# Gate products and bias row spread among the first projection units, and an earlier copy of the second unit

## What was changed

TensorE computes the first gate product ahead of unit 1, the second behind it, then unit 2, and the bias row behind unit 2. ScalarE copies the result of unit 1 ahead of the gate's three functions, not behind them. No operation is added or removed.

```diff
             project_first()
 
-            project(1)
-
             pe.wait_ge(lr_ready, 1)
             pe.wait_ge(zeroed, 4)
             pe.wait_ge(gate_in, 16)
-            for t in range(NT):
+
+            def gate_logits(t):
                 mm(bank[4 + t][:, :], gate_lrT[:, P * t:P * (t + 1)], gate_w, start=True, stop=True).then_inc(logit_psum, 1)
+
+            gate_logits(0)
+            project(1)
+            gate_logits(1)
+            project_wide(2, 0)
 
             pe.wait_ge(rel_in_s, 32)
             mm(bank[7][0:4, :], rel_in, bucket_sb, start=True, stop=True).then_inc(bias_row_psum, 1)
-            project_wide(2, 0)
@@
             copy_projection(0)
             high_part(3)
 
+            copy_projection(1)
             for t in range(NT):
                 act.wait_ge(logit_psum, t + 1)
                 fn(log_a[:, t, :], bank[4 + t][:, :], ACT.Abs).then_inc(act_step, 1)
@@
             for t in range(NT):
                 fn(log_a[:, t, :], log_a[:, t, :], ACT.Ln, bias=1.0).then_inc(soft_ready, 1)
-            copy_projection(1)
             high_part(4)
```

## The computation

```python
h = x @ w_in[i]                                    # (256, 3104), split into eight parts
gq, gk, gv, gg, glr, dq, dk, dv = jnp.split(h, IN_OFFSETS, axis=-1)

# gated linear attention: decay gates from the low-rank part glr
logit = jnp.einsum('bsdr,drk->bsdk', lr, w_gate) + b_gate
log_a = jax.nn.log_sigmoid(logit.astype(jnp.float32)) / GATE_NORMALIZER
o_gla = gla_chunked(qh, kh, vh, log_a, ...)        # both directions, cumulative sums of log_a

# differential attention: relative bias from a table of 32 buckets, 4 heads
bias = rel_bias[t5_bucket(kpos[None, :] - qpos[:, None])]
s = jnp.einsum('cbhqd,cbhkd->cbhqk', qb, kh) + bias
p = jax.nn.softmax(s, axis=-1)

mix = jnp.concatenate([o_gla, o_diff], axis=-1) @ w_out_mix[i]
x = layer_norm(ALPHA * x + mix, ...)               # then the experts, then layer 1
```

## Baseline

| what | value |
|---|---|
| three runs, median (lowest to highest) | 1082.78 us (1080.56 to 1083.43) |
| the profiled execution: its time; its span | 1078.87 us; 1077.0 us |
| TensorE busy | 1030.8 us, 96% of the span |
| DMA, mean over the span | 401 GB/s |
| granted clock of TensorE, 23.2 to 26.0, 26.0 to 31.0, 31.0 to 34.0 us | 0.98, 0.67, 1.00 of full |
| last matmul of unit 0; first of unit 1 | starts 16.40 us; 17.09 us |
| last matmul of unit 1 | starts 22.83 us |
| ScalarE: copy of unit 0; `high_part(3)`; the gate's Abs | start 23.22; 23.70; 25.50 us |
| ScalarE: the gate's Ln; copy of unit 1 | start 29.06; 30.12 us, the copy 0.58 us long |
| matmuls of unit 2 follow each other every | 0.43 us at the half clock, 0.23 us at full |
| landing of the two DMAs of the bias rows, after issue | 49.7 us (to memory), 8.1 us (back) |
| first softmax logits on VectorE, which read the bias | start 91.23 us |

### Profiler output for the unedited kernel

One profiled execution on the slowest core, in us unless ns is written; L12 is line 12 of the kernel. 1 busy time (PEld: TensorE's weight loads), 2 busy tenths in 40 slices (PEclk: granted clock), 3 DMA queues, 4 the chain that ended last, 5 costly groups with the idle time before them and its releaser, 6 DMA issues.

```text
span 1077.0 us, 12210 instructions
## 1 busy us (share of the span) xinstructions
PE 1030.8 (96%) x5132; PEld 453.2 (42%) x5132; DVE 254.4 (24%) x548; ACT 151.1 (14%) x276; POOL 7.4 (1%) x18
## 2 busy tenths in 40 slices
PE   8999999999999999999999699999999999989995
PEld 6897673333333333333333563333333333333331
DVE  4657751111111111111111641111111111101114
ACT  4746421000000000000001230000000000000001
POOL 1000000000000000000000000000000000000000
PEclk9999999999999999999999899999999999999998
DMA  9858798999999999999999999999999999999994
GB/s 344 291 176 325 287 383 324 415 438 433 431 427 429 433 430 434 433 429 429 431 431 424 428 414 431 431 438 430 428 428 429 432 434 433 430 429 428 425 422 183
DMA packets 24955, 432.10 MB, mean 401 GB/s; under 512 B 3549, under 2 KB 3949, under 8 KB 7104
## 3 DMA queue, kind: packets, MB, share of 16 engines
q1 hardware_dynamic: 23184, 427.95, 93.8%
q0 software_dynamic: 1712, 3.29, 1.4%
HBM read 429.13 MB, written 2.10 MB: 400 GB/s over the span
## 4 chain that ended last, share of the span: by engine, by line
PE 73%; DMA 18%; DVE 5%; ACT 2%; issue 2%; SPq 0%; DVEq 0%
PE bank L910 50%; DMA ring<-w_gate_dram 13%; PE bank L597 4%; PE bank L924 4%; PE bank L890 4%; DMA ring<-w_up_dram 4%; PE bank L615 2%; PE bank L617 2%; PE bank L616 2%; DMA ring<-w_in_units_dram 1%; DVE slot_r L1278 1%; PE bank L1037 1%; PE bank L955 1%; DVE small L1465 1%; DVE x_sb L1473 1%
## 5 line engine op out<-in xcount | busy, mean ns | idle before, releaser
L910 PE MATMUL bank<-ring,arena 128*64 128x512 f32 x2048 | 456.3, 598 | 12.3 <-DMA ring<-w_gate_dram 9.6
L910 PEld LDWEIGHTS bank<-ring,arena 128*64 128x64 f32 x2048 | 145.8, 137 | 311.8 <-issue 305.2
L910 PE MATMUL bank<-ring,xT 128*64 128x512 f32 x1024 | 226.8, 595 | 0.3 <-DMA ring<-w_down_dram 0.3
L1581 DVE TENSOR_TENSOR xT<-xT,bank 128x512 f32<-128x512 f32 x32 | 22.0, 687 | 466.9 <-PE bank L910 466.9
L910 PEld LDWEIGHTS bank<-ring,xT 128*64 128x64 f32 x1024 | 71.1, 137 | 133.3 <-issue 127.4
L1233 ACT ACTIVATE xT<-bank 128x512 f32<-128x512 f32 x32 | 19.1, 597 | 479.4 <-PE bank L910 479.4
L1587 DVE COPY xT<-bank 128x512 f32<-128x512 f32 x32 | 22.1, 691 | 213.8 <-PE bank L910 213.8
L924 PE MATMUL bank<-xT 64*128 64x512 f32 x256 | 63.6, 615 | 1.8 <-DVE xT L1587 1.8
L890 PE MATMUL bank<-x_sb,arena 128*64 128x512 f32 x272 | 64.3, 593 | 0.0
L1054 ACT ACTIVATE arena<-bank 128x512 f32<-128x512 f32 (+1 forms) x38 | 21.4, 562 | 270.2 <-PE bank L890 267.5
L924 PEld LDWEIGHTS bank<-xT 64*128 64x128 f32 x256 | 22.0, 186 | 44.6 <-DVE xT L1587 23.8
(11 more groups left out here) (189 smaller groups left out, 600.8 us busy)
## 6 DMA issues: line engine op xcount, KB each, us to landing
ring<-w_gate_dram SPq DMA_DIRECT2D x27, 4096.0 KB, 33.3
ring<-w_up_dram SPq DMA_DIRECT2D x27, 4096.0 KB, 36.1
ring<-w_down_dram SPq DMA_DIRECT2D x27, 4096.0 KB, 34.6
ring<-w_gate_dram SPq DMA_DIRECT2D x6, 2048.0 KB, 12.0
ring<-w_up_dram SPq DMA_DIRECT2D x6, 2048.0 KB, 14.2
ring<-w_down_dram SPq DMA_DIRECT2D x6, 2048.0 KB, 12.6
ring<-w_in_units_dram SPq DMA_DIRECT2D x11, 1024.0 KB, 21.5
ring<-w_gate_dram SPq DMA_DIRECT2D x8, 1024.0 KB, 28.1
```

Of the source, the lines that this page charges most:

```text
L910: last = mm(dst[SLOTS * h:SLOTS * (h + 1), :], lhs[:, k % 4, SLOTS * (k // 4):SLOTS * (k // 4 + 1)], fours(weight, h) if columns else weig ...
L1581: v.tensor_tensor(hidden, silu_g, bank[5][:, :], ALU.mult).then_inc(h_ready, 1)
```

## Timing with the edit

The kernel needs nearly the same time, 0.22% more.

The changed kernel takes 1083.24 us (median of 20 runs, 1082.12 to 1085.86), the kernel before 1081.04 us in the same comparison (20 runs, 1079.17 to 1083.43). The ratio is 1.0022, 95% interval 1.0016 to 1.0029: the kernel is slower by 0.22%, some 2.4 us. That is inside the range of the prediction and within 0.3%, but more than twice the 0.85 us of its sum. That the forecast of 1083.6 us lies within 0.4 us of the measured time is luck: the sum starts from 1082.8 us, the median of three runs, some 1.7 us above that of twenty, and its delay is some 1.4 us short of the 2.2 us between the medians. In the profiled executions the spans are 1077.0 and 1080.3 us, 3.3 us apart.

The account below looks back on a forecast made before the run. The prediction took unit 3 to be held by VectorE's low part behind the late bias row, and TensorE to be the limit afterwards. It summed 1082.8 + 0.85 = 1083.6 us, range 1081.3 to 1086.5.

Parts of the forecast that it names:

- the 0.85 us of its sum: Whole kernel: the later start of unit 3, 0.85 us, added to 1082.8 us to give 1083.6 us.
- the clock stays full in unit 2: TensorE, unit 2: with the thin products apart the clock probably stays full, 24 matmuls at 0.23 us.
- unit 2 ends some 3.7 us earlier, near 29.9: TensorE: unit 1 ends near 23.4, the second gate product near 24.4, unit 2 near 29.9 instead of 33.6 us.
- That gain is not kept: VectorE: bias row near 30.9 instead of 26.0, then copy and gate operations; low_part(3) ends at 35.0 instead of 33.2 us.
- Unit 3 starts 0.85 us later: TensorE: unit 3 waits for low_part(3) and starts at 35.05 us, where it started at 34.2 behind the transposes.
- only 0.5 us later, no longer holds VectorE: ScalarE's softplus, ahead of VectorE's gate operations: it comes only 0.5 us later and is no longer what holds VectorE.
- the 0.4 us that the prediction saw to be won: VectorE: if the bias row did not hold it, 0.4 us is won; chance 0.04 for faster by over 0.3%.
- just the 0.85 us go on: Behind unit 3, TensorE is the limit again, so 0.85 us goes on to the mixer's end.
- The rows of the bias might arrive too late for the softmax (1087 us): Bias rows land near 90, softmax wants them near 92; transfers 3 us longer give 1087 us; chance of slower 0.11.
- Most of the delay reaches the end: Behind the mixer: with TensorE 96% busy later, most of the 0.85 us goes on to the end of the kernel.

## Afterwards

### Why the prediction was right about the direction and short on the size

The main cause: the bias row's product now stands behind unit 2 on TensorE (units are the 1 MB pieces of the projection's weights), and VectorE must copy it before the gate operations and the low part of unit 3, without which TensorE cannot start unit 3. That low part starts at 33.54 us in place of 30.93, TensorE idles for 3.65 us, and unit 3 starts 1.88 us later and then takes 6.95 us in place of 5.58, the clock at half for its first matmuls. 1.88 + 1.37 = 3.25 us by which the rest of the first layer's mixer moves. The run that shows it: with the bias row's product alone put back ahead of unit 2, the cumulative products started at 40.23 us in place of 42.81, and the kernel took 1081.02 us, a ratio to before of 1.0003 (0.9993 to 1.0012), where the change has 1.0022 (1.0016 to 1.0029). So 2.58 of the 3.25 us are the bias row's. The other 0.67 us stay when only the other two moves are made (one trace of each kernel, so part of it may be an execution's own).

The forecast time, 1083.6 us against 1083.24, is nearer than the working behind it: the starting time of 1082.8 us was 1.7 us above the later median of the kernel before (1081.04 us), and the delay of 0.85 us was 1.4 us short of the 2.2 us between the medians. That the two errors nearly cancel is luck.

- *With the thin products (two gate products on 33 rows, the bias row on 32) apart, the clock stays full in unit 2, and unit 2 ends some 3.7 us earlier, near 29.9.* Right in kind: its matmuls take 0.39 us in place of 0.63, and the bias row behind it starts at 30.60 us. Of the 0.7 us that this is late, 0.35 stand ahead of the first gate product, which started at 16.88 us; a gate product by itself took 1.05 us where half of a pair took 0.95; and unit 2 took 5.67 us, not 24 times 0.23. To spread all three was more than the clock needed: with the bias row directly behind the second gate product (2.0 us of thin work together, where it was 2.9 before), unit 2 ran at full clock as well.
- *That gain is not kept, as VectorE does the low part of unit 3 behind the bias copy.* Right. With the copy on VectorE placed behind that low part, unit 3 started at 34.35 us in place of 35.86. The Trainium skill states in "PSUM — Partial Sum Buffer", section "Engine vs sequencer instructions", that the queues of ScalarE, VectorE and GpSimd are strict first in, first out. The trace agrees: VectorE idled 7.51 us ahead of the copy of a 4x512 row, with the operations behind it in its list waiting too.
- *Unit 3 starts 0.85 us later, at 35.05 in place of 34.2.* Mis-sized: it was 1.88 us. 0.8 us more come from the later bias row, whose copy on VectorE started at 31.73 in place of 30.9, and 0.2 us from unit 3 having started at 33.98 before, not at 34.2.
- *The softplus on ScalarE (the functions of the gate, which the gate operations wait for), only 0.5 us later, no longer holds VectorE.* Right that it did not, but it was 1.0 us later (its Ln starts at 30.09 in place of 29.06). So the 0.4 us that the prediction saw to be won if the bias row did not hold VectorE were not there: with that product back ahead of unit 2, unit 3 started at 34.63 us, 0.65 us later than before.
- *From the start of unit 3 on TensorE is the limit again, so that just the 0.85 us go on.* This is the step that failed: a fall of the clock in unit 3 was put at nothing. The clock was followed through unit 2, not through the gap that the same sum had opened ahead of unit 3. Of the granted clock the windows of the changed kernel show 1.00 from 26 to 31 us and 0.71 from 35.8 to 41 us, and unit 3 took 1.37 us more. Before, the fall in unit 2 cost next to nothing, as the second half of unit 2 waited for ScalarE's copy of unit 1 in any case (it started at 30.75 us, behind 0.27 us of idle time); now it stands where nothing absorbs it. With the gap filled by 15 full matmuls, unit 3 started at 35.67 us and took 5.58 us again; with 15 short ones in the same place it took 7.84. The Trainium skill, "TensorE: Matmul & The Clock Gate", section "Part 1: The HAM clock gate", says that the throttled state is the default and that activity releases it; here 1.2 GHz followed idle and thin stretches ahead of a unit (0.63 us a matmul), and 2.4 GHz came back within the unit, behind dense work (0.39 us).
- *The rows of the bias might arrive too late for the softmax (1087 us).* It did not happen. They are read back 4.2 us later (81.23 in place of 77.02), and that transfer landed 6.1 us after its issue, before 8.1. The softmax moved by 3.2 us as well, and its first logits waited for the scores on TensorE, 0.61 us, as before.
- *Most of the delay reaches the end.* Right by the medians, as far as they can be told apart. The bias row put back, VectorE's copy placed behind the low part, the change, and the bias row alone moved had delays of 0.67, 1.97, 3.25 and 10.17 us at the cumulative products, and came out at +0.3, +1.4, +2.4 and +8.4 us. In the one pair of traces the way is less plain: the delay is 3.25 us at the cumulative products, 1.91 at the pooling products between the layers and 0.52 at the start of the second layer; ahead of the second layer a group of 32 matmuls took 7.17 us with the change and 8.86 before. The 3.3 us between the spans arise anew behind 912 us, where the two traces wait differently for the experts' weights, so their size does not show that the first delay was carried through. Which of this belongs to the change and which to the two executions was not separated.

The earlier copy on ScalarE and the split of the gate products brought nothing by themselves: with both in place and the bias row where it was, the kernel is where it started (ratio 1.0003). There the transposes behind unit 2 started 2.2 us earlier than before (31.44 in place of 33.63), but that only turned into 2.60 us of idle TensorE, since the softplus held the low part of unit 3.

### What to carry to other kernels

A small product moved later on one engine delays all that stands behind its reader on the next engine: look at the reader's list, not at the product's own. When a sum shows that a gap opens on TensorE, price the work behind the gap at the half clock as a second case, and ask whether the fall of the clock before stood in a place where a wait absorbed it. Work that is won ahead of a fixed wait is won for nothing unless the wait moves as well. And a forecast that comes out near the measured time is checked term by term: here two errors of 1.7 and 1.4 us hid each other.

### What was not expected of the hardware

Gaps of like length did not have like effects. With the bias row's product directly ahead of the transposes of the keys and the gap, TensorE idled 2.26 us and unit 3 then ran at half clock for a time (7.18 us); with that product ahead of unit 2, TensorE idled 2.60 us and the clock stayed full (5.60 us). With the bias row alone moved, TensorE idled 2.89 us directly behind twelve full matmuls, and the clock was at half from the first matmul on (0.63 us each, twelve in 5.4 us). The idle time named beside a matmul is not enough to tell the clock. That the thin work next to the gap counts with it fits the first pair, but these are single traces, and no run kept all else alike; the cause is not shown.

Fifteen more matmul instructions early in the program went with a stand of TensorE that was 12 to 14 us longer, half a millisecond later. The stand ahead of the pooling products between the layers, for which the profile shows no releaser, was 7.1 us before, 6.9 with the change, 19.0 with 15 full matmuls added and 21.4 with 15 short ones; the five kernels without added instructions had 6.9 to 7.4. Against the kernel before, the two came out 8.0 and 11.3 us slower, and one of the six executions with 15 full matmuls took 1081.48 us, with no added time to be seen. The page of the kernel before has

```profile
q8 instruction: 45, 0.74, 0.3%
```

and that of the kernel with the gap filled

```profile
q8 instruction: 47, 0.77, 0.3%
```

so two more packets of instructions were loaded, and so they were with the short matmuls. A late load of the code that follows the loop of the experts would fit; it was not tried by itself and stays a guess. The Trainium skill, "Runtime: NRT & Kernel Launch", section "Instruction fetch mechanics", says that a taken branch to code outside the fetched pages stalls the engine until that code has come. An experiment that adds instructions must therefore be read in the trace of its own stretch, not by its total time alone.
